# The order of VectorE's and ScalarE's work at the edges of the feed-forward stages in a two-layer transformer kernel

## The chip, the core and the metric

The kernel runs on one core of a Trainium2 chip. The metric is the device time of one execution in microseconds; several runs are made and their median is given. TensorE does the matrix products and the transposes, ScalarE (ACT) activations, casts and squares, VectorE (DVE) elementwise work and sums, SyncE (SP) issues nearly all loads, one after the other in program order. GpSimd (POOL) only makes the rotary tables at the start.

## The reference

Two layers, one sequence of 256 tokens, width 1024, float32. The conditioning vector scales, shifts and gates three sublayers per layer:

```
cond = silu(c)
for l in range(2):
    sh1, sc1, g1, ..., g3 = split(cond @ ada_w[l] + ada_b[l], 9)
    u = rms_norm(h, norm_g[l, 0]) * (1 + sc1) + sh1
    h = h + 0.5 * g1 * swiglu(u, ffn_w_in[l, 0], ffn_w_out[l, 0])
    u = rms_norm(h, norm_g[l, 1]) * (1 + sc2) + sh2
    h = h + g2 * hybrid_mixer(u, ...)
    u = rms_norm(h, norm_g[l, 2]) * (1 + sc3) + sh3
    h = h + 0.5 * g3 * swiglu(u, ffn_w_in[l, 1], ffn_w_out[l, 1])
```

`swiglu(u, w_in, w_out)` is `(silu(gate) * up) @ w_out` with `gate, up` the halves of `u @ w_in`; the inner width is 2816. The mixer is attention of three kinds on projections of `u`.

## The kernel before, in words

**Stages.** In order of time there are six: for each layer `l` a feed-forward stage `f = 0`, the mixer, and a feed-forward stage `f = 1`. All engines' programs are written out by hand in that order and tied by semaphores; no engine reorders its own work.

**A feed-forward stage** runs over `NB = 11` blocks of 256 inner columns. Block `b` needs a `wide` tile (gate and up weights, 2 MB, four loads of 512 KB; a half of k each for two of them, so that parts `c = 0, 1` need the first half and `c = 2, 3` the second) and a `tall` tile (the rows of `w_out`, one load of 1 MB). Two slots of each exist. Products are made in a split of float32 into a rounded high part and the rest: ScalarE casts `wide` to `wh` in four pieces (`round_wide`, line 953) and `tall` to `th` in two (`round_tall`, line 960); VectorE subtracts to get `wlo` (`rest_wide`, line 1320) and `tlo` (`rest_tall`, line 1349). TensorE makes gate and up (`gate_up_first`, line 564, for block 0; `gate_up`, lines 581 to 583, for the others), ScalarE the SiLU `fs` (line 987), VectorE the product `fa` (line 1418), TensorE turns `fa` (`turn_f`, line 593), ScalarE rounds it to `fh` (line 965), VectorE makes the rest `fl` (`rest_f`, line 1355), and TensorE adds block `b` to the output (`down`, lines 602 to 606). The order on TensorE is: product of block 0; then for each block `b` the product of `b` and the down product of `b - 1`, with `turn_f(0)` in the middle of product 1, `turn_f(1)` and `turn_f(10)` in the middle of the down product of the block before; last the down product of block 10. After it VectorE adds the result to `h` in four quarters (`residual`, lines 1342 and 1343), ScalarE squares `h`, VectorE makes the scale of the norm and the scaled rows `hs` (line 1248), TensorE turns them (line 544), and VectorE modulates them (`modulate`, line 1256).

Within a stage ScalarE does in block `b`: `round_f(b - 1)`, the four casts of block `b + 1`'s `wide` tile, the two casts of block `b`'s `tall` tile, SiLU of block `b`. VectorE does: `rest_f(b - 1)`, the four splits of `b + 1`, a conditioning step, the two `tall` splits of `b`, `fa`, in the last three blocks sums for the modulation (`mod_round`), another conditioning step. In the last block of layer 0's stage `f = 1` the casts and splits of block `b + 1` are those of layer 1's first block.

**Conditioning.** The product `cond @ ada_w` of later sublayers is made on VectorE during the feed-forward stages, in steps (`ada_step`, lines 1329 and 1331) that multiply a 1 MB piece of `ada_w` by one value per partition and add it to `acc` or `accm`. Stage `f = 0` has 24 pieces; `F0_PIECES` says which pieces belong to which block. Pieces 16 to 23 fill `accm`, which the mixer's score steps use from their fourth on. Two slots hold the pieces: the load of a piece waits until the piece two before it has been used (`fill_ada`, line 366).

**SP's queue.** For each block SP issues the two halves of `wide` of block `b + 2`, with the block's first and second conditioning piece after the first and the second half, then the `tall` load of block `b + 1` (line 359), then further pieces of the block. After the stage come the mixer's loads (`fill_wide`, line 351): two loads of 832 KB for the first projection (`F_LAT`), then those of the second (`F_CMPIN`), both into slots that are free once the last two blocks' products are done; the later ones wait for projections.

```
if n >= 2:
    sp.wait_ge(ada_used, n - 1)
sp.dma_start(ada[:, n % 2, 0:width], src).then_inc(ada_in[n % 2], 16)
```

**The mixer's start.** TensorE turns sums into gate rows (line 631), turns the scaled rows, waits for both loads of `F_LAT` and projects (line 686). VectorE scales, modulates, adds the gate rows (`gate_part`, line 1220), and goes on with the latent norms (line 1461), which need the projection.

Of the kernel before, what the change touches and what calls it, by code (L numbers as in the profile page):

```python
# [89 lines left out]
ADAW = 2 * DM  # L90
ADA_F0, ADA_F1 = 3 * KD, 2 * KD
ADA_L = ADA_F0 + ADA_F1
F0_PIECES = [(0, 1), (2, 3), (4, 5), (6, 7), (8, 9), (10, 11), (12, 13), (14, 15, 16), (17, 18), (19, 20, 21), (22, 23)]
ROUNDS = (6, 6)
ROUND_AT = {NPAIR - 3: (0, 1), NPAIR - 2: (2, 3), NPAIR - 1: (4, 5)}
NB = NPAIR
# [5 lines left out]
def hybrid_kernel(nc, x, c, positions, ada_w, ada_b, norm_g, ffn_w_in, ffn_w_out, w_in, w_out,  # L102
                  a_sinks, a_qk_g, b_q_lat_g, b_kv_lat_g, b_w_uq, b_w_ukv, b_qk_nope_g, b_qk_rope_g,
                  c_qk_g, c_cmp_pe, c_cmp_w1, c_cmp_w2, c_gate_w, c_gate_b, consts, out):
    with ExitStack() as ctx:
# [149 lines left out]
        def wide_at(l, n):  # L255

            pieces = [1 if WIDE_M <= m < WIDE_B else 2 for m in range(WIDE)]
            return 16 * (l * sum(pieces[n % 2::2]) + sum(pieces[n % 2:n + 1:2]))
# [13 lines left out]
        def gu_bank(b, t):  # L272

            return 6 + t if b == 1 else t
# [9 lines left out]
        def u_at(l, j, k):  # L284

            return 20 * l + (0, 8, 12)[j] + k + 1
# [59 lines left out]
        def _(sp):  # L346
# [45 lines left out]
            def ada_f0(l, n):  # L392

                k, e = (n // 2, n % 2) if n < 2 * KD else (n - 2 * KD, 2)
                fill_ada(ada_at(l, 0, n), ADAW, ada_w[l, k * P:(k + 1) * P, ADAW * (e + 1):ADAW * (e + 2)])
# [12 lines left out]
            def ffn(l, f):  # L408
# [6 lines left out]
                for b in range(NB):  # L415
                    for c in range(2):
                        if b + 2 < NB:
                            ffn_wide(l, f, b + 2, c)
                        if f == 0:
                            for n in F0_PIECES[b][c:c + 1]:  # L420
                                ada_f0(l, n)
# [4 lines left out]
                    if f == 0:  # L426
                        for n in F0_PIECES[b][2:]:
                            ada_f0(l, n)
# [473 lines left out]
        def _(act):  # L902
# [44 lines left out]
            def round_wide(l, f, b, c):  # L947

                n = (WIDE_A, WIDE_B)[f] + b
                if c % 2 == 0:  # L950
                    act.wait_ge(wide_in[n % 2][c // 2], wide_at(l, n))
                raw = wide[:, n % 2, :].rearrange("p (e k n) -> p e k n", e=2, k=KD)[:, :, 2 * c:2 * c + 2, :]
                nc.scalar.copy(wh[:, (n + 1) % 2, :, 2 * c:2 * c + 2, :], raw).then_inc(wh_ready, 1)  # L953

            def round_tall(l, j, m):

                n = (TALL_A, TALL_M, TALL_B)[j] + m // 2
                if m % 2 == 0:
                    tall_wait(act, l, n)
                nc.scalar.copy(th[:, n % 2, m % 2, :], tall[:, n % 2, m % 2 * DM:(m % 2 + 1) * DM]).then_inc(th_ready, 1)  # L960

            def round_f(l, f, b):

                act.wait_ge(ft_ready, ff_at(l, f, b))
                nc.scalar.copy(fh[b % 2][:, :, :].rearrange("p a n -> p (a n)"), ps[:, 2, :]).then_inc(fh_s, 1)  # L965

            def ffn(l, f, last=False):
                if l or f:
                    squares(l, 2 * f)
                    round_u(l, 2 * f)  # L970
                else:
                    for c in range(4):
                        round_wide(l, f, 0, c)
                        round_u(l, 0, range(2 * c, 2 * c + 2))
                for b in range(NB):
                    if b:
                        round_f(l, f, b - 1)
                    for c in range(4):
                        if b + 1 < NB:
                            round_wide(l, f, b + 1, c)  # L980
                        elif f == 1 and not last:
                            round_wide(l + 1, 0, 0, c)
                    for a in range(2):
                        round_tall(l, 2 * f, 2 * b + a)
                    act.wait_ge(gu_ready, gu_at(l, f, b, 1))
                    for t in range(NT):
                        A(fs[:, t, :], ps[:, gu_bank(b, t), 0:SEQ], ACT.Silu).then_inc(silu_ready, 1)  # L987
                round_f(l, f, NB - 1)

            def copy_proj(l, chunk):  # L990
                fill = CHUNKS[chunk]
# [166 lines left out]
        def _(dve):  # L1158
# [59 lines left out]
            def gate_part(slot, hf, bank):  # L1218
                g = grow[:, slot, hf * 512:(hf + 1) * 512]
                return tt(g, ps[:, bank, :], g, ALU.add)  # L1220
# [93 lines left out]
            def rest_wide(l, f, b, c):  # L1314

                n = (WIDE_A, WIDE_B)[f] + b
                ks = slice(2 * c, 2 * c + 2)
                raw = wide[:, n % 2, :].rearrange("p (e k n) -> p e k n", e=2, k=KD)[:, :, ks, :]
                dve.wait_ge(wh_ready, ff_at(l, f, b, c, 4))
                tt(wlo[:, n % 2, :, ks, :], raw, wh[:, (n + 1) % 2, :, ks, :].bitcast(F32), ALU.subtract)\  # L1320
                    .then_inc(wl_ready, 1)
# [23 lines left out]
            def rest_tall(l, j, m):  # L1345

                n = (TALL_A, TALL_M, TALL_B)[j] + m // 2
                dve.wait_ge(th_ready, rows_at(l, j, m))
                tt(tlo[:, n % 2, m % 2, :], tall[:, n % 2, m % 2 * DM:(m % 2 + 1) * DM],  # L1349
                   th[:, n % 2, m % 2, :].bitcast(F32), ALU.subtract).then_inc(tl_ready, 1)  # L1350
# [7 lines left out]
            def ada_step(l, f, n):  # L1358

                if f == 0:  # L1360
                    k, part = (n // 2, acc[:, n % 2 * ADAW:(n % 2 + 1) * ADAW]) if n < 2 * KD else (n - 2 * KD, accm[:, :])
                    ada_sum(l, 0, n, k, part, ADAW)
                elif l == DEPTH - 1:
                    if n % 2 == 0:
                        ada_sum(l, 1, n // 2, n // 2, acc[:, 0:DM], DM)
                elif n % 2 == 0:
                    ada_sum(l, 1, n, n // 2, acc[:, 0:DM], DM)
                else:
                    ada_sum(l, 1, n, n // 2, acc[:, DM:3 * DM], ADAW)
                if n == 2 * KD - 1:  # L1370
                    V.memset(small[:, 0:1], 0.0).then_inc(acc_ready, 1)
                elif n == 3 * KD - 1:
                    V.memset(small[:, 1:2], 0.0).then_inc(accm_ready, 1)
# [15 lines left out]
            def ffn(l, f, last=False):  # L1389
                j = 2 * f  # L1390
                rounds = 2 if last else ROUNDS[f]
                pieces = F0_PIECES if f == 0 else [(2 * b, 2 * b + 1) for b in range(KD)] + [()] * 3
                if l or f:
                    scale_rows(l, j)
                modulate(l, j, uf, range(4))
                if not (l or f):
                    for c in range(4):
                        rest_wide(l, f, 0, c)
                for k in range(KD):
                    dve.wait_ge(u_ready, u_at(l, j, k))  # L1400
                    tt(ul[:, k, :], uf[:, k, :], uh[:, k, :].bitcast(F32), ALU.subtract).then_inc(ul_ready, 1)

                for b in range(NB):
                    if b:
                        rest_f(l, f, b - 1)
                    for c in range(4):
                        if b + 1 < NB:
                            rest_wide(l, f, b + 1, c)
                        elif f == 1 and not last:
                            rest_wide(l + 1, 0, 0, c)  # L1410
                    if b:
                        for n in pieces[b - 1][1:]:
                            ada_step(l, f, n)
                    for a in range(2):
                        rest_tall(l, j, 2 * b + a)
                    for t in range(NT):
                        dve.wait_ge(silu_ready, ff_at(l, f, b, t, 2))
                        tt(fa[:, t, :], fs[:, t, :], ps[:, gu_bank(b, t), SEQ:2 * SEQ], ALU.mult).then_inc(fa_s, 1)
                    for r in ROUND_AT.get(b, ()):
                        if r < rounds:  # L1420
                            mod_round(l, f, r)
                    for n in pieces[b][0:1]:
                        ada_step(l, f, n)
                rest_f(l, f, NB - 1)
                for n in pieces[NB - 1][1:]:
                    ada_step(l, f, n)
                if f == 0:

                    V.tensor_copy(latg[:, 0:2], vt[:, 0, bass.ds(l * 2 + 56, 2)])
                    V.tensor_copy(pe2[:, :], vt[:, 0, bass.ds(l * 32 + 62, 32)])  # L1430
                    V.tensor_copy(latg[:, 2:3], vt[:, 0, bass.ds(l + 60, 1)]).then_inc(mod_lat, 1)
                    dve.wait_ge(mod_lat, l + 1)
                residual(l, j)
# [15 lines left out]
            def mixer(l):  # L1449
                scale_rows(l, 1)  # L1450
                modulate(l, 1, u, (0, 2))
                for hf in range(2):
                    dve.wait_ge(mod_ps, rounds_at(l, 0, ROUNDS[0] + hf))
                    gate_part(1, hf, 2 + hf).then_inc(mod_red, 1)
                dve.wait_ge(s_small, (l + 1) * 160)

                copied(l, 0)
# [231 lines left out]
```

## Time and profile before

| | |
|---|---|
| median of 3 runs | 1285.21 us (1284.4 to 1289.14) |
| profiled execution, its own time | 1286.14 us |
| its span, first to last instruction | 1284.3 us |
| mean granted TensorE clock | 0.953 of full |
| busy: TensorE, VectorE, ScalarE | 92%, 68%, 36% of the span |
| DMA | 253.70 MB, mean 198 GB/s |

How to read it: a span is divided into instructions of the engines. Times in rows are microseconds from the span's start unless they say ns. A timeline row has start, duration, engine, line, operation, out<-in; a bracket at its end gives the idle time of the engine before it and what ended it. PE is TensorE's matmul, PEld its weight load, SPq is SP's sequencer, whose rows are DMA issues. L1418 is line 1418 of the kernel. The granted clock is a share of 2.4 GHz; 0.50 is 1.2 GHz.

### The profile page before, as it was taken

The page shows a single profiled execution, that of the slowest core. Times are in us where ns is not written, and L with a number is a line of the kernel's source. Part 1 is how long each engine was busy: PE and PEld are TensorE (multiplying, and loading weights), DVE is VectorE, ACT ScalarE, POOL GpSimd, SP SyncE. Part 2 cuts the span into 40 slices and gives each one's busy share as a digit, 9 for nine tenths or more (in the row PEclk, how much of TensorE's full clock was granted, in tenths as well). Part 3 has the DMA queues.
Part 4 walks back from the last instruction along what each step waited for, and adds up shares of the span by engine and source line. Part 5 has one row for each costly group of instructions (what it writes and reads, how often), then busy time and mean ns, then how long its engine had stood idle before and what let it go on. Part 6 is the DMA issues. An engine that isn't in the chain of part 4 may idle for free.

```text
span 1284.3 us, 13525 instructions
## 1 busy us (share of the span) xinstructions
PE 1186.2 (92%) x5163; PEld 886.8 (69%) x5163; DVE 868.9 (68%) x1579; ACT 467.5 (36%) x833; POOL 25.9 (2%) x30
## 2 busy tenths in 40 slices
PE   3889999899899988999967999998998998999998
PEld 2668888556565576888846888885565655788887
DVE  6877787738676676777367777766576677745553
ACT  2434443111255453344234443421113454534441
POOL 6100000000000000000000000000000000000000
PEclk9989999997879998999989999999987999999999
DMA  9898896455401038877446888962752001576641
GB/s 356 289 328 307 314 337 252 150 131 196 132 1 66 34 127 300 293 271 266 131 135 240 307 320 314 358 243 56 188 195 68 33 34 33 199 244 228 213 147 66
DMA packets 153461, 253.70 MB, mean 198 GB/s; under 512 B 9639, under 2 KB 128053, under 8 KB 145205
## 3 DMA queue, kind: packets, MB, share of 16 engines
q1 hardware_dynamic: 152692, 251.53, 57.0%
q10 hardware_dynamic: 704, 1.30, 0.3%
q8 instruction: 41, 0.67, 0.2%
q14 instruction: 24, 0.19, 0.0%
HBM read 251.76 MB, written 1.05 MB: 197 GB/s over the span
## 4 chain that ended last, share of the span: by engine, by line
PE 80%; DVE 11%; DMA 5%; SPq 1%; ACT 1%; issue 1%; DVEq 0%
PE ps L581 10%; PE ps L583 10%; PE ps L582 10%; PE ps L686 10%; PE ps L602 7%; PE ps L606 7%; PE ps L604 7%; DMA tall<-in_ffn_w_out_dram 4%; PE ps L564 4%; PE ps L731 2%; PE ps L796 2%; PE ps L593 2%; PE ps L706 1%; PE ps L705 1%; PE ps L695 1%; DVE h L1343 1%
## 5 line engine op out<-in xcount | busy, mean ns | idle before, releaser
L581 PE MATMUL ps<-wh,uh 128*128 128x512 f32 x640 | 252.6, 395 | 0.0
L583 PE MATMUL ps<-wlo,uh 128*128 128x512 f32 x640 | 249.6, 390 | 0.0
L582 PE MATMUL ps<-wh,ul 128*128 128x512 f32 x640 | 249.2, 389 | 0.0
L1320 DVE TENSOR_TENSOR wlo<-wide,wh 128x1024 fp32r<-128x1024 f32 x176 | 204.5, 1220 | 18.7 <-ACT wh L953 18.7
L953 ACT CAST wh<-wide 128x1024 fp32r<-128x1024 f32 x176 | 173.2, 1050 | 33.5 <-DMA wide<-in_ffn_w_in_dram 33.5
L602 PE MATMUL ps<-th,fh 128*128 128x512 f32 x352 | 144.9, 412 | 10.4 <-DVE fl L1355 10.4
L606 PE MATMUL ps<-tlo,fh 128*128 128x512 f32 x352 | 141.4, 402 | 0.0
L604 PE MATMUL ps<-th,fl 128*128 128x512 f32 x352 | 141.4, 402 | 0.0
L1349 DVE TENSOR_TENSOR tlo<-tall,th 128x1024 fp32r<-128x1024 f32 x104 | 123.3, 1221 | 22.9 <-ACT th L960 22.0
L583 PEld LDWEIGHTS ps<-wlo,uh 128*128 128x128 f32 x640 | 120.1, 188 | 25.6
L582 PEld LDWEIGHTS ps<-wh,ul 128*128 128x128 f32 x640 | 120.3, 188 | 24.1
L581 PEld LDWEIGHTS ps<-wh,uh 128*128 128x128 f32 x640 | 120.2, 188 | 23.9
L960 ACT CAST th<-tall 128x1024 fp32r<-128x1024 f32 x104 | 104.7, 1048 | 85.0 <-DMA tall<-in_ffn_w_out_dram 84.9
L686 PE MATMUL ps<-wide,u 128*128 128x512 f32 (+2 forms) x320 | 126.1, 554 | 0.0
L1331 DVE SCALAR_TENSOR_TENSOR acc<-ada,cond,acc 128x2048 f32<-128x2048 f32 (+1 forms) x49 | 100.2, 2044 | 31.8 <-DMA ada<-in_ada_w_dram 31.6
L965 ACT CAST fh<-ps 128x512 fp32r<-128x512 f32 x44 | 25.8, 587 | 218.8 <-PE ps L593 218.8
L686 PEld LDWEIGHTS ps<-wide,u 128*128 128x128 f32 x320 | 61.4, 194 | 59.5 <-issue 54.1
L602 PEld LDWEIGHTS ps<-th,fh 128*128 128x128 f32 x352 | 69.2, 197 | 26.1 <-issue 12.0
L604 PEld LDWEIGHTS ps<-th,fl 128*128 128x128 f32 x352 | 69.0, 196 | 15.2 <-issue 1.0
L606 PEld LDWEIGHTS ps<-tlo,fh 128*128 128x128 f32 x352 | 68.7, 195 | 15.0
L1355 DVE TENSOR_TENSOR fl<-ps,fh 128x512 fp32r<-128x512 f32 x44 | 30.4, 691 | 67.9 <-ACT fh L965 67.3
L987 ACT ACTIVATE fs<-ps 128x256 f32<-128x256 f32 x88 | 28.9, 380 | 120.6 <-PE ps L583 113.3
(255 smaller groups left out, 1366.6 us busy)
## 6 DMA issues: line engine op xcount, KB each, us to landing
wide<-in_ffn_w_in_dram SPq DMA_DIRECT2D x176, 512.0 KB, 5.0
ada<-in_ada_w_dram SPq DMA_DIRECT2D x60, 1024.0 KB, 7.8
tall<-in_ffn_w_out_dram SPq DMA_DIRECT2D x44, 1024.0 KB, 6.5
wide<-in_w_in_dram SPq DMA_DIRECT2D x14, 1024.0 KB, 7.8
tall<-in_w_out_dram SPq DMA_DIRECT2D x8, 1024.0 KB, 7.3
ada<-in_ada_w_dram SPq DMA_DIRECT2D x16, 512.0 KB, 5.8
wide<-in_c_cmp_w_dram SPq DMA_DIRECT2D x4, 1024.0 KB, 10.3
wide<-in_w_in_dram SPq DMA_DIRECT2D x4, 832.0 KB, 7.9
```

Of the source, the lines that this page charges most:

```text
L581: mm(o, uh[:, k, rows_], wh[:, hsl, :, k, :], start=(k == 0), stop=False, skip_group_check=True)
L582: mm(o, ul[:, k, rows_], wh[:, hsl, :, k, :], start=False, stop=False, skip_group_check=True)
L583: i = mm(o, uh[:, k, rows_], wlo[:, s, :, k, :], start=False, stop=(k == KD - 1), skip_group_check=True)
L602: mm(y[:, t, hf, :], hi[:, toks], th[:, slot, a, cols], start=(first and x == 0), stop=False, skip_group_check=True)
L604: mm(y[:, t, hf, :], lo[:, toks], th[:, slot, a, cols], start=False, stop=False, skip_group_check=True)
L606: i = mm(y[:, t, hf, :], hi[:, toks], tlo[:, slot, a, cols], start=False, stop=(last and x == len(rows) - 1), skip_group_check=True)
L686: i = mm(ps[:, banks + t, 0:width], u[:, k, t * P:(t + 1) * P], wv[:, k, :], start=(k == 0), stop=(k == KD - 1))
L953: nc.scalar.copy(wh[:, (n + 1) % 2, :, 2 * c:2 * c + 2, :], raw).then_inc(wh_ready, 1)
L960: nc.scalar.copy(th[:, n % 2, m % 2, :], tall[:, n % 2, m % 2 * DM:(m % 2 + 1) * DM]).then_inc(th_ready, 1)
L1320: tt(wlo[:, n % 2, :, ks, :], raw, wh[:, (n + 1) % 2, :, ks, :].bitcast(F32), ALU.subtract)\
L1331: stt(part, piece, cond[:, k:k + 1], part, ALU.mult, ALU.add).then_inc(ada_used, 1)
L1349: tt(tlo[:, n % 2, m % 2, :], tall[:, n % 2, m % 2 * DM:(m % 2 + 1) * DM], th[:, n % 2, m % 2, :].bitcast(F32), ALU.subtract).then_inc(tl_ ...
```

## The change

Four things change; nothing is computed differently.

1. In block 0 of every feed-forward stage ScalarE does SiLU before the two `tall` casts. VectorE does two of the four splits of block 1, then `fa`, then the other two splits and the two `tall` splits.
2. In the last block of layer 0's stage `f = 1` ScalarE's casts of layer 1's first `wide` tile move behind `round_f` of that block. VectorE's splits of it move: two behind `rest_f`, ahead of the residual, and two into layer 1's stage, between modulation and the split of `u`.
3. In the last block of a stage VectorE does no conditioning step behind the sums or behind `rest_f`.
4. `F0_PIECES` gives piece 21 to block 10 with 22 and 23, and VectorE does these three steps in the mixer, behind the gate parts. SP goes through the same list when it issues loads.

```
-F0_PIECES = [(0, 1), (2, 3), (4, 5), (6, 7), (8, 9), (10, 11), (12, 13), (14, 15, 16), (17, 18), (19, 20, 21), (22, 23)]
+F0_PIECES = [(0, 1), (2, 3), (4, 5), (6, 7), (8, 9), (10, 11), (12, 13), (14, 15, 16), (17, 18), (19, 20), (21, 22, 23)]
...
                     if b:
                         round_f(l, f, b - 1)
-                    for c in range(4):
-                        if b + 1 < NB:
+                    if b + 1 < NB:
+                        for c in range(4):
                             round_wide(l, f, b + 1, c)
-                        elif f == 1 and not last:
-                            round_wide(l + 1, 0, 0, c)
-                    for a in range(2):
-                        round_tall(l, 2 * f, 2 * b + a)
+                    if b:
+                        for a in range(2):
+                            round_tall(l, 2 * f, 2 * b + a)
                     act.wait_ge(gu_ready, gu_at(l, f, b, 1))
                     for t in range(NT):
                         A(fs[:, t, :], ps[:, gu_bank(b, t), 0:SEQ], ACT.Silu).then_inc(silu_ready, 1)
+                    if b == 0:
+                        for a in range(2):
+                            round_tall(l, 2 * f, a)
                 round_f(l, f, NB - 1)
+                if f == 1 and not last:
+                    for c in range(4):
+                        round_wide(l + 1, 0, 0, c)
...
                 modulate(l, j, uf, range(4))
-                if not (l or f):
-                    for c in range(4):
+                if f == 0:
+                    for c in range(2 if l else 0, 4):
                         rest_wide(l, f, 0, c)
...
                     if b:
                         rest_f(l, f, b - 1)
-                    for c in range(4):
-                        if b + 1 < NB:
+                    if b + 1 < NB:
+                        for c in range(4 if b else 2):
                             rest_wide(l, f, b + 1, c)
-                        elif f == 1 and not last:
-                            rest_wide(l + 1, 0, 0, c)
                     if b:
                         for n in pieces[b - 1][1:]:
                             ada_step(l, f, n)
-                    for a in range(2):
-                        rest_tall(l, j, 2 * b + a)
+                        for a in range(2):
+                            rest_tall(l, j, 2 * b + a)
...
+                    if b == 0:
+                        for c in range(2, 4):
+                            rest_wide(l, f, b + 1, c)
+                        for a in range(2):
+                            rest_tall(l, j, a)
...
-                    for n in pieces[b][0:1]:
-                        ada_step(l, f, n)
+                    if b < NB - 1:
+                        for n in pieces[b][0:1]:
+                            ada_step(l, f, n)
                 rest_f(l, f, NB - 1)
-                for n in pieces[NB - 1][1:]:
-                    ada_step(l, f, n)
+                if f == 1 and not last:
+                    for c in range(2):
+                        rest_wide(l + 1, 0, 0, c)
...
                     gate_part(1, hf, 2 + hf).then_inc(mod_red, 1)
+                for n in F0_PIECES[NB - 1]:
+                    ada_step(l, 0, n)
                 dve.wait_ge(s_small, (l + 1) * 160)
```

## Rows read from the trace of the kernel before

**Rows 1.** The page's head and its part 1, first line

```profile
span 1284.3 us, 13525 instructions
...
PE 1186.2 (92%) x5163; PEld 886.8 (69%) x5163; DVE 868.9 (68%) x1579; ACT 467.5 (36%) x833; POOL 25.9 (2%) x30
```

**Rows 2.** The page's part 4, the chain that ended last, by engine

```profile
PE 80%; DVE 11%; DMA 5%; SPq 1%; ACT 1%; issue 1%; DVEq 0%
```

**Rows 3.** The list of waits: waiter, releaser: total us, times, longest us

```profile
PE ps L593 <- DVE fa L1418: 29.4, 5, 7.4
...
PE ps L602 <- DVE fl L1355: 10.4, 3, 4.3
```

**Rows 4.** Timeline, blocks 0 and 1 of layer 0's second feed-forward stage

```profile
472.27 0.43 SPq L359 DMA_DIRECT2D tall<-in_ffn_w_out_dram  x1
...
474.35 0.60 PE L593 MATMUL ps<-cst,fa 128*128 128x128 f32 x4
...
485.43 1.99 ACT L960 CAST th<-tall 128x1024 fp32r<-128x1024 f32 x2 [4.18 <-DMA tall<-in_ffn_w_out_dram]
...
487.33 0.65 ACT L987 ACTIVATE fs<-ps 128x256 f32<-128x256 f32 x2
...
489.33 1.11 PE L593 MATMUL ps<-cst,fa 128*128 128x128 f32 x4 [6.18 <-DVE fa L1418]
```

**Rows 5.** Timeline, last block of layer 0's first feed-forward stage

```profile
224.50 2.35 DVE L1331 SCALAR_TENSOR_TENSOR accm<-ada,cond,accm 128x2048 f32<-128x2048 f32 x1 [2.04 <-DMA ada<-in_ada_w_dram]
...
230.83 0.60 PE L593 MATMUL ps<-cst,fa 128*128 128x128 f32 x4
...
234.67 0.69 DVE L1215 TENSOR_REDUCE msum<-ps 128x4 f32<-128x512 f32 x1 [2.95 <-PE ps L627]
...
235.69 2.35 DVE L1331 SCALAR_TENSOR_TENSOR accm<-ada,cond,accm 128x2048 f32<-128x2048 f32 x1
...
238.91 0.47 PE L602 MATMUL ps<-th,fh 128*128 128x512 f32 x1 [4.27 <-DVE fl L1355]
```

**Rows 6.** Timelines of ScalarE, TensorE and VectorE, end of layer 0's second feed-forward stage

```profile
643.68 2.00 ACT L953 CAST wh<-wide 128x1024 fp32r<-128x1024 f32 x2 [11.73 <-DMA wide<-in_ffn_w_in_dram]
...
652.76 1.11 PE L593 MATMUL ps<-cst,fa 128*128 128x128 f32 x4 [7.35 <-DVE fa L1418]
...
658.32 0.69 DVE L1215 TENSOR_REDUCE msum<-ps 128x4 f32<-128x512 f32 x1 [4.69 <-PE ps L627]
...
660.17 0.47 PE L602 MATMUL ps<-th,fh 128*128 128x512 f32 x1 [1.89 <-DVE fl L1355]
...
661.92 0.69 DVE L1342 SCALAR_TENSOR_TENSOR sq<-ps,grow 128x512 f32<-128x512 f32 x1 [1.89 <-PE ps L606]
...
666.65 0.69 DVE L1343 TENSOR_TENSOR h<-h,sq 128x512 f32<-128x512 f32 x1
```

**Rows 7.** Timelines of VectorE and TensorE, end of stage one and layer 0's mixer start

```profile
246.98 0.69 DVE L1343 TENSOR_TENSOR h<-h,sq 128x512 f32<-128x512 f32 x1
...
254.43 1.28 DVE L1220 TENSOR_TENSOR grow<-ps,grow 128x512 f32<-128x512 f32 x2
...
253.38 19.95 PE L686 MATMUL ps<-wide,u 128*128 128x416 f32 x64
```

**Rows 8.** SP's timeline at 227 us, and a load's size and us to landing

```profile
226.88 0.33 SPq L366 DMA_DIRECT2D ada<-in_ada_w_dram  x1
...
227.73 0.58 SPq L351 DMA_DIRECT2D wide<-in_w_in_dram  x1
...
wide<-in_w_in_dram SPq DMA_DIRECT2D x1, 832.0 KB, 8.9
```

**Rows 9.** Stretches: length, busy us of each engine, granted clock, DMA share, GB/s

```profile
73.84:79.51 5.67, 5.67 (x16) 4.56 (x17) 4.36 (x4) 3.60 (x5) 0.00 (x0) 0.50 1.04 374
...
489.33:492.52 3.19, 3.19 (x10) 2.66 (x11) 2.73 (x4) 2.04 (x3) 0.00 (x0) 0.50 1.10 408
...
297.97:311.60 13.63, 13.63 (x56) 11.52 (x56) 12.40 (x45) 1.94 (x6) 0.00 (x0) 0.50 0.39 121
```

## The prediction, made before the changed kernel was run

> **What bounds the kernel now.** The page's head gives the span and TensorE's busy time: 92% of the span [rows 1]; the chain that ended last lies on TensorE for 80% and on VectorE for 11% [rows 2]. So a change must shorten TensorE's idle times or the half-clock stretches behind them; work of other engines counts only where TensorE waits for it. The list of waits gives the two idle groups near the edited code [rows 3]: five waits of the transposes of `fa` for VectorE (29.4 us) and three of the down product for `fl` (10.4 us). The timelines say where they stand: four of the five in the second block of a feed-forward stage, the fifth and longest in the last block of layer 0's second stage; the three for `fl` after the last block of the first three stages.
>
> A second block [rows 4]: `fa` of block 0 is no problem (its transpose at 474.35 waits for nothing). The second `tall` load is issued at 472.27 and cast at 485.43, SiLU of block 1 stands behind that cast on ScalarE, the product behind that on VectorE, and TensorE waits 6.18 us. The end of stage one [rows 5]: VectorE ends the mod sums at about 235.7, runs a conditioning step of 2.35 us, only then makes `fl`, and TensorE has waited 4.27 us. The end of layer 0's second stage [rows 6]: ScalarE waits 11.73 us for layer 1's first `wide` load, with SiLU and `fa` of block 10 behind it; TensorE stands 7.35 us.
>
> **The change, part by part.** The sum is made against the profiled execution, 1286.14 us (span 1284.3 [rows 1] and 1.84 around it); that is 0.93 over the median of the runs, 1285.21.
>
> *First blocks.* SiLU and `fa` of block 0 move ahead of the `tall` cast and split, and two `wide` splits of block 1 move behind `fa`. TensorE never waited for `fa` of block 0 [rows 4]. The moved `wide` splits are needed only behind that transpose, by block 1's second half of k, and cost 2 x 1.2 us; the `tall` splits only by the down product, half a product later. In block 1 the order stays cast, SiLU, and the load is issued after the same product as before. Cost and gain 0; were the cover too short, the later splits would show as TensorE waits of 1 to 2 us. In layer 1's first stage two more splits stand between `uf` and `ul`; `ul` is wanted by the last third of the first product, and two splits are shorter than its first two thirds, so 0 too.
>
> *End of the first stage, both layers.* Without the conditioning step `fl` comes 2.38 us sooner. The wait falls from 4.27 to 1.89, which is what the end of layer 0's second stage already has, at 660.17 [rows 6], without a conditioning step. There the time from the down product's start to the end of the last addition to `h` is 666.65 + 0.69 - 660.17 = 7.17 us; here it is 246.98 + 0.69 - 238.91 = 8.76 [rows 5, 7], with TensorE at half clock. With the short wait I take 7.17: `h` ends 2.38 + 1.59 = 3.97 us sooner. If the clock still falls it is 2.38; if no wait were left, 5.9.
>
> *End of layer 0's second stage.* SiLU no longer stands behind the load, so the 7.35 us go, and the half-clock stretch behind them: from the transpose to the second mod sum it is 658.32 - 652.76 = 5.56 us [rows 6] against 234.67 - 230.83 = 3.84 at full clock [rows 5]. That is 9.07. But two splits of layer 1 now stand between `fl` and the residual: from 660.17 at most two of about 1.2 us, to 662.4, where the residual began at 661.92. Cost 0.5. Gain 8.6; bounds 6.9 (clock not won) and 9.1. Their input is there: layer 1's first half lands by 643.7, when the cast began [rows 6], and the casts would run at about 647.
>
> *The conditioning pieces and SP's queue.* The same list drives SP. Pieces 21 and 22 are now issued in block 10, and piece 23 after them waits, by the two-slot rule, until VectorE has done step 21. The trace shows that rule at work: step 21 ends at 224.50 + 2.35 = 226.85 [rows 5], and piece 23 is issued at 226.88 [rows 8]. The mixer's first projection loads stand right behind it on SP; the second of them, issued at 227.73, lands 8.9 us later, at 236.63, hence 9.75 us after piece 23's issue [rows 8]. Today that is 17 us before TensorE wants them, at 253.38 [rows 7]. In the changed kernel step 21 runs in the mixer, behind the gate sums, and SP stands in front of piece 23 until then. The gate sums end at 254.43 + 1.28 = 255.71 [rows 7], less 3.97 is 251.74; step 21 ends at 254.1; the loads land at 254.1 + 9.75 = 263.9. TensorE, ready at 253.38 - 3.97 = 249.4, waits 14.5 us, and starts its first projection 10.5 us later than today. Behind that load are the second projection's, landing some 3 us after, before the first projection is done; everything later in the mixer waits for projections, so the whole mixer moves by 10.5. On VectorE step 23 waits for its piece, and behind it stand the latent norms, which need the first projection anyway: steps 22 and 23 lie inside TensorE's wait. Layer 1 repeats it: 21.0 us together. If only the loads' own 8.9 us counted, it is 0.9 less each. The Trainium skill ("DMA: Bandwidth & Descriptors", Anatomy of one DMA) fits a transfer as 2.0 us plus its bytes over 436 GB/s. By it the three loads' 2,752 KB would take 8.5 us, an estimate, where the rows have 9.75; the total would be 2.5 us lower; the measured value is kept.
>
> *The clock after that wait.* No row shows a 14 us wait here. The five waits of TensorE for `fa` [rows 3] are followed by stretches at half clock, 1.2 for 2.4 GHz, of 3.19 to 5.67 us [rows 9]; half of that is lost, 1.6 to 2.8, and I take 2.2 per layer: 4.4. Far above lies a stretch of 13.63 us [rows 9], which follows no wait.
>
> Sum: -8.6 + 21.0 + 4.4 = +16.8 us, the 3.97 being inside the 10.5. 1286.14 + 16.8 = 1302.9; less the 0.93, a median of **1302**. What is late next: nothing else in the mixer, since DMA is nearly idle there.
>
> **The rivals.**
> *First blocks pay after all (faster).* If the edit freed block 1's transposes, four waits, 29.4 - 7.35 = 22 us, would go, and four half-clock stretches of 2.2: 31 us, giving 1271. For it: they are TensorE's largest waits near the edit. Against: the wait is block 1's, behind a load whose issue and cast keep their places [rows 4]. It decides from 17 us won there. 0.04.
> *The queue does not hold the mixer's loads (faster; the change does not do what its list says).* Then only gains are left: 2 x 3.97 + 8.6 = 16.5, giving 1269. For it: today the loads come 17 us early. Against: SP issued piece 23 within 0.03 us of step 21's end [rows 5, 8], and the loads follow it in program order. 0.03.
> *The hold costs half* (loads landing about 5 us sooner than worked out): within 0.5%, about 1288. No row lands so fast: 8.9 us for the last load alone. 0.04.
> *The clock stays low through the first projection*, as in the 13.63 us stretch: 6.8 instead of 2.2, twice, +9.2: 1311. For it: the wait is twice as long as the longest of those five [rows 3]. Against: all five waits are followed by 5.67 us or less. 0.11.
> *The forecast*: 0.78.
>
> **How the numbers follow.** The forecast's own unknowns: the clock after the wait -1.2 to +1.2 for both layers, the landing -1.8, the stage ends' clock +3.2 if not won, layer 0's second stage -0.5 to +1.7, and the runs of before spread from 1284.4 to 1289.14. Below that is 1302 - 1.2 - 1.8 - 0.5 - 0.8 = 1297.7, above it 1302 + 1.2 + 3.2 + 1.7 + 3.9 = 1312, which takes in the low-clock case: the range is 1297 to 1312. It leaves out the three rivals that come out lower, 0.11. A measurement of this kernel can tell 0.5%, 6.4 us, from no change. Slower by more: forecast and low clock, 0.89; within: 0.04; faster: 0.07.
>
> **What would show it.** Right: per layer one long wait of SP on VectorE before a conditioning load, from block 10 until the mixer's gate sums are made; TensorE idle some 14 us before each mixer's first projection, released by the `wide` load, with half clock after; the wait of `fa` down from five to four (22 us) and that of `fl` from 10.4 to three times 1.9; ScalarE's 11.73 us wait gone from the last block. Wrong: first projections that start at about 249 and 881 less the shift; or second blocks without their wait of about 6 us.

## The result, and the profile after

The changed kernel takes 1304.99 us, the median of three runs (1299.88 to 1307.19), against 1285.21. The ratio to the kernel before is 1.0138, with a 95% interval of 1.0081 to 1.0195: slower, by 20 us by the medians and by 18 by the ratio, which here and below is taken over all runs and not from the two medians. The profiled execution took 1307.19 us, the longest of the three.

Head of the page, TensorE's line and the chain by engine, of the changed kernel:

```profile
span 1305.4 us, 13525 instructions
...
PE 1192.3 (91%) x5163; PEld 891.6 (68%) x5163; DVE 869.4 (67%) x1579; ACT 467.9 (36%) x833; POOL 25.9 (2%) x30
...
PE 79%; DVE 10%; DMA 6%; SPq 2%; issue 1%; ACT 1%; DVEq 0%; ACTq 0%
```

The number of instructions is that of [rows 1]. TensorE is busy 6.1 us longer for the same matmuls, so more of them ran at half clock, and the other 15 us of the longer span are idle time. The chain has gained DMA and SP's sequencer where it lost TensorE and VectorE [rows 2].

The list of waits of the changed kernel (waiter, releaser: total us, times, longest us), TensorE's lines:

```profile
PE ps L686 <- issue: 28.7, 2, 14.3
...
PE ps L593 <- DVE fa L1421: 21.3, 4, 7.4
...
PE ps L602 <- DVE fl L1360: 5.7, 3, 1.9
```

The last two answer to [rows 3]: the wait for `fa` has lost its fifth occurrence, the other four stand; that for `fl` is three times 1.9. New is the first line: before each mixer's first projection TensorE stands 14.3 us. The releaser "issue" means that the profile names none; the timeline and the landing of the loads, further down, say what it was. SP's own waits, of the kernel before, then of the changed one:

```profile
SPq L366 <- DVE accm L1331: 40.6, 10, 7.2
```

```profile
SPq L366 <- DVE accm L1336: 98.2, 10, 32.8
```

Ten waits of SP for conditioning steps stand in both; together they grew by 57.6 us, and the longest is 32.8 us instead of 7.2. Where it ends, in the timeline of layer 0's mixer:

```profile
252.10 1.28 DVE L1225 TENSOR_TENSOR grow<-ps,grow 128x512 f32<-128x512 f32 x2
253.30 4.73 DVE L1336 SCALAR_TENSOR_TENSOR accm<-ada,cond,accm 128x2048 f32<-128x2048 f32 x2
255.68 0.33 SPq L366 DMA_DIRECT2D ada<-in_ada_w_dram  x1
256.05 7.10 SPq L351 DMA_DIRECT2D wide<-in_w_in_dram  x4
260.73 2.35 DVE L1336 SCALAR_TENSOR_TENSOR accm<-ada,cond,accm 128x2048 f32<-128x2048 f32 x1 [2.69 <-DMA ada<-in_ada_w_dram]
263.15 0.06 DVE L1378 MEMSET small<- 128x1 f32 x1
...
265.56 1.03 PE L686 MATMUL ps<-wide,u 128*128 128x416 f32 x1 [14.35 <-issue]
```

Read it downwards: the gate sums, then step 21 (the first half of the 4.73 us row), then at once piece 23's load, then the four projection loads that stood behind it since the last block, and 9.9 us after piece 23's issue the projection. VectorE has ended all three steps by then: step 23 is the row at 260.73, and ends at 263.08. In the kernel before those loads were issued from 227 us on, and the projection began at 253.38 [rows 7, 8].

After the wait the clock is low. Stretches of the changed kernel (length, busy us of each engine, granted clock, DMA share, GB/s):

```profile
236.75:240.16 3.41, 3.41 (x9) 2.63 (x9) 0.69 (x1) 0.00 (x0) 0.00 (x0) 0.50 0.00 0
265.56:270.88 5.32, 5.32 (x8) 2.83 (x9) 0.00 (x0) 0.00 (x0) 0.00 (x0) 0.50 0.67 181
677.07:680.48 3.41, 3.41 (x13) 3.02 (x12) 3.41 (x9) 2.61 (x7) 0.00 (x0) 0.50 0.00 0
903.78:909.17 5.39, 5.39 (x8) 2.84 (x9) 0.00 (x0) 0.00 (x0) 0.00 (x0) 0.50 0.67 184
```

The second and fourth stand behind the two waits. The first lies in the last down product of layer 0's first stage, the third in the transposes and the first matmuls of layer 1's first stage; they come up again below.

What was won stands at the end of layer 0's second stage, [rows 6] before. ScalarE's timeline there, in the changed kernel:

```profile
655.98 0.66 ACT L986 ACTIVATE fs<-ps 128x256 f32<-128x256 f32 x2 [4.74 <-PE ps L583]
659.58 0.59 ACT L965 CAST fh<-ps 128x512 fp32r<-128x512 f32 x1 [2.94 <-PE ps L593]
660.07 3.89 ACT L953 CAST wh<-wide 128x1024 fp32r<-128x1024 f32 x4
```

SiLU waits for the product and nothing else; layer 1's casts come after `fh` and find their load there.

Where the time went is easiest seen by the length of each sublayer, from the end of one residual (the fourth addition to `h`) to the end of the next, in us of the profiled executions. For layer 0's mixer, the row that ends it before (the one that starts it is the first of [rows 7]), then the two rows of the changed kernel:

```profile
449.95 0.69 DVE L1343 TENSOR_TENSOR h<-h,sq 128x512 f32<-128x512 f32 x1
```

```profile
244.65 0.69 DVE L1348 TENSOR_TENSOR h<-h,sq 128x512 f32<-128x512 f32 x1
464.21 0.69 DVE L1348 TENSOR_TENSOR h<-h,sq 128x512 f32<-128x512 f32 x1
```

| | layer 0, f=0 | mixer | f=1 | layer 1, f=0 | mixer | f=1 |
|---|---|---|---|---|---|---|
| before | 247.68 | 202.97 | 216.70 | 212.19 | 202.67 | 199.71 |
| changed | 245.34 | 219.55 | 207.17 | 211.52 | 219.62 | 199.75 |
| difference | -2.33 | +16.59 | -9.53 | -0.67 | +16.95 | +0.03 |

They add up to +21.04, the difference of the spans (1305.39 and 1284.35 before rounding). Two mixers lose 33.6 us, the stages win 12.5.

### The profile page after: what moved, and what is told of

It is laid out like the page before. It is cut to its first block, busy times and chain, and to the rows that moved or that the text cites. A ratio compares the mean times of both kernels' runs of the same rounds, so it can differ in the third digit from the quotient of the medians.

```text
span 1305.4 us, 13525 instructions
## 1 busy us (share of the span) xinstructions
PE 1192.3 (91%) x5163; PEld 891.6 (68%) x5163; DVE 869.4 (67%) x1579; ACT 467.9 (36%) x833; POOL 25.9 (2%) x30
## 4 chain that ended last, share of the span: by engine, by line
PE 79%; DVE 10%; DMA 6%; SPq 2%; issue 1%; ACT 1%; DVEq 0%; ACTq 0%
PE ps L581 10%; PE ps L583 10%; PE ps L582 10%; PE ps L686 10%; PE ps L602 7%; PE ps L604 7%; PE ps L606 7%; DMA tall<-in_ffn_w_out_dram 4%; PE ps L564 4%; PE ps L796 2%; PE ps L731 2%; PE ps L593 2%; PE ps L706 1%; PE ps L705 1%; DVE h L1348 1%
## 5 line engine op out<-in xcount | busy, mean ns | idle before, releaser
L686 PE MATMUL ps<-wide,u 128*128 128x512 f32 (+2 forms) x320 | 130.0, 567 | 28.7 <-issue 28.7
L582 PEld LDWEIGHTS ps<-wh,ul 128*128 128x128 f32 x640 | 120.3, 188 | 24.1
L1421 DVE TENSOR_TENSOR fa<-fs,ps 128x256 f32<-128x256 f32 x88 | 33.1, 417 | 69.9 <-ACT fs L986 69.9
## 6 DMA issues: line engine op xcount, KB each, us to landing
wide<-in_c_cmp_w_dram SPq DMA_DIRECT2D x4, 1024.0 KB, 10.4
```

The source lines that it names most:

```text
L582: mm(o, ul[:, k, rows_], wh[:, hsl, :, k, :], start=False, stop=False, skip_group_check=True)
L686: i = mm(ps[:, banks + t, 0:width], u[:, k, t * P:(t + 1) * P], wv[:, k, :], start=(k == 0), stop=(k == KD - 1))
```

## The experiments

The theory was that SP's queue makes the loss: piece 23's load waits for a step that now lies in the mixer, and the mixer's first loads stand behind it. The rivals were that VectorE's three steps are themselves what lengthens the mixer, and that the new orders of the blocks make a loss. Four kernels were made to tell these apart.

**The old list alone** (`e1_keep21`).

```diff
-... (17, 18), (19, 20), (21, 22, 23)]
+... (17, 18), (19, 20, 21), (22, 23)]
```

> The changed kernel with the old list of pieces: piece 21 stays in block 9/10, steps 22 and 23 stay in the mixer. Theory (queue): piece 23's load no longer waits for a step of the mixer, so the mixer's loads are issued in the last block again; the 16.6 and 17.0 us by which the two mixers grew go, and only the gains are left (2.3 at the end of stage one, 9.5 at the end of layer 0's second stage, 0.7 to 2.4 in layer 1's first): about 1272 us, SP's longest wait for a conditioning step under 8 us, no wait of TensorE before the first projection. Rival (VectorE's work in the mixer): two of three steps still stand in the mixer, so two thirds of the mixers' growth stay: about 1294 us.

Measured: 1269.04 us, ratio 0.9865 to the kernel before (0.985 to 0.988). The mixers are 202.08 and 202.78 us long, TensorE has no wait before the projection, and SP's issues are back in the last block:

```profile
227.66 0.33 SPq L366 DMA_DIRECT2D ada<-in_ada_w_dram  x1
228.03 7.05 SPq L351 DMA_DIRECT2D wide<-in_w_in_dram  x4
```

One step moved back across the stage's end is worth 36 us. Two steps in the mixer cost nothing here: behind them VectorE still idles 4.88 us until the first half of the projection is out and the latent norms can begin.

**All three steps in the mixer, but the load in another place of SP's order** (`e4_load_last`).

```diff
                         for n in F0_PIECES[b][2:]:
-                            ada_f0(l, n)
+                            if n != 3 * KD - 1:
+                                ada_f0(l, n)
...
                           (gu_ready, gu_at(l, 0, NB - 1, 1)))
+                ada_f0(l, 3 * KD - 1)
                 n += 1
```

> The changed kernel with all three steps in the mixer, but SP issues piece 23's load behind the loads of the first two projections instead of ahead of them. Theory (queue): the mixer's loads are issued in the last block, SP's long wait for step 21 stands behind them and holds nothing that is needed before the first projection is done: about 1272 us, as with the old list. Rival (VectorE's work in the mixer): nothing is gained against the changed kernel, 1300 to 1307 us.

Measured: 1269.44 us, ratio 0.9872 (0.9856 to 0.9889), mixers of 202.88 and 202.37 us. This is the sharpest of the four: VectorE's program is that of the changed kernel, and SP still waits long for the steps, up to 24.1 us at a time, but nothing needed soon stands behind:

```profile
SPq L366 <- DVE accm L1338: 80.3, 10, 24.1
```

So the rival of VectorE's work falls, and the length of a wait on SP does not tell its cost by itself; what is queued behind it does.

**The conditioning part on the kernel before** (`e2_only_pieces`). The edit is the change's list, its missing steps in the last block, and its three steps in the mixer.

> The kernel before with the conditioning part of the change alone (new list, three steps in the mixer, none behind the last block). Theory (queue): both mixers grow by 16.6 to 17.0 us as in the changed kernel, both first stages gain 2.3: 1285.2 + 33.6 - 4.7 = about 1314 us. Rival (the loss comes from the new order of the blocks, and the pieces cost nothing): 1280 to 1285 us.

Measured: 1312.44 us, ratio 1.0205 (1.019 to 1.022); mixers +17.09 and +17.22, the first stages -3.70 and -4.40, where 2.3 each was expected. The whole loss is in this part.

**The change without the conditioning part** (`e3_no_pieces`).

> The changed kernel without the conditioning part (old list, steps where they were). Theory: the order of the first blocks gives nothing, the end of layer 0's second stage gives 9.5 us: about 1276 us, the waits of TensorE for fl back at 10.4 us. Rival (the block orders bring the loss): 1300 us or more.

Measured: 1276.18 us, ratio 0.9926 (0.991 to 0.9942), layer 0's second stage -9.07 us, `fl` waits at 10.4 us as before. In its profiled execution, the longest of its four (1278.89 us), layer 1's first stage is 2.16 us longer; a half-clock stretch of 3.41 us (662.79 to 666.20) lies in that stage's transposes and first matmuls, where the kernel before has none. The two halves add up: +27.1 and -9.1 on 1285.32 make 1303.3, where the changed kernel has 1304.99.

**Block 0's order on the kernel before** (`e5_block0_only`), which parts what the first blocks give from what the end of layer 0's second stage gives:

```diff
-                    for a in range(2):
-                        round_tall(l, 2 * f, 2 * b + a)
+                    if b:
+                        for a in range(2):
+                            round_tall(l, 2 * f, 2 * b + a)
...
+                    if b == 0:
+                        for a in range(2):
+                            round_tall(l, 2 * f, a)
```

(the same on VectorE, with two `wide` splits behind `fa`)

> The kernel before with the new order in block 0 alone. Theory: TensorE never waited for fa of block 0, and the wait for fa of block 1 stands behind the second tall load, whose issue and cast keep their places: no difference, 1283 to 1287 us, four waits for fa of about 22 us in the second blocks as before. Rival (the first blocks pay): the waits of the second blocks get shorter, up to 31 us gained, 1255 to 1275 us.

Measured: 1285.97 against 1286.19 us, ratio 1.0004 (0.9995 to 1.0013): no difference. The transpose of block 1 still waits behind the second `tall` load, in this kernel's timeline:

```profile
470.56 0.75 DVE L1422 TENSOR_TENSOR fa<-fs,ps 128x256 f32<-128x256 f32 x2 [5.04 <-ACT fs L988]
...
473.59 0.43 SPq L359 DMA_DIRECT2D tall<-in_ffn_w_out_dram  x1
...
475.39 0.60 PE L593 MATMUL ps<-cst,fa 128*128 128x128 f32 x4
...
485.99 1.99 ACT L960 CAST th<-tall 128x1024 fp32r<-128x1024 f32 x2 [3.85 <-DMA tall<-in_ffn_w_out_dram]
...
489.89 1.11 PE L593 MATMUL ps<-cst,fa 128*128 128x128 f32 x4 [5.69 <-DVE fa L1422]
```

The transpose at 475.39, block 0's, waits for nothing, the one at 489.89 for 5.69 us, as in [rows 4]. Together with the run of the change without its conditioning part, this puts the 9 us of that kernel at the end of layer 0's second stage.

**TensorE kept at work in the wait** (`e7_warm`), for the size of the clock's term. Only matmuls of zeros are added, into a bank that nothing reads before it is written again.

```diff
                 turn_rows(l, 1)
+                for _ in range(60):
+                    mm(ps[:, 1, :], zb[:, 0:P], zb[:, :], start=True, stop=True)
                 project(l, F_LAT, 416, 0)
```

> The changed kernel with 60 matmuls of zeros, 128x512 in bf16, between the turned rows and the first projection, some 13 us of TensorE's 14.3 us wait. Theory: the wait itself stays, but TensorE goes into the projection at the full clock, so each mixer is shorter by half of the 5.3 us stretch at half clock: 219.6 to 216.9 us each, about 1299 us. Rival (the half clock belongs to the projection, not to the idle time before it): mixers of 219.6 us and 1300 to 1307 us.

Measured: 1297.82 us, ratio to the kernel before 1.0097 (1.0083 to 1.011); mixers of 217.23 and 217.21 us. Layer 0's projection starts where it did and runs at full clock:

```profile
265.47:270.80 5.33, 5.33 (x16) 2.94 (x17) 0.00 (x0) 0.00 (x0) 0.00 (x0) 1.00 0.67 183
```

In the changed kernel the same stretch held 8 matmuls, here 16. The clock's share of each mixer's loss is thus 2.3 to 2.4 us, and the wait's the other 14.3 and 14.5. The profiled execution is 9.4 us shorter than the changed kernel's, of which 4.7 stand in the mixers; another 4.2 stand in layer 1's first stage, which this edit does not touch, and where the two half-clock stretches of 3.41 us that the changed kernel has there (677.07 and 875.04) are missing. No run shows that this part is an effect of the matmuls.

**The first blocks where the wait is** (`e8_block1_too`). If the wait is block 1's, the new order should be given to block 1. On the kernel with the old list:

```diff
-                    if b:
+                    if b > 1:
                         for a in range(2):
                             round_tall(l, 2 * f, 2 * b + a)
...
-                    if b == 0:
+                    if b <= 1:
                         for a in range(2):
-                            round_tall(l, 2 * f, a)
+                            round_tall(l, 2 * f, 2 * b + a)
```

(the same on VectorE, with block 1's conditioning step behind `fa` too)

> The changed kernel with the old list (e1_keep21), and block 0's new order given to block 1 as well: SiLU ahead of the tall casts, fa ahead of two wide splits, the conditioning step and the tall splits. Theory: this is where the first blocks' wait stands; the four waits for fa of 22 us go, with the half-clock stretches behind them, some 2 us each: 1269 - 22 - 9 = about 1238 us. Rival (the tall load is needed then anyway): TensorE waits in the next down product for the tall split instead, 1260 to 1270 us.

Measured: 1245.16 us, ratio 0.9686 (0.9673 to 0.9699). In its list of waits the line of `fa` is nearly gone; first that of the old-list kernel, then this one's:

```profile
PE ps L593 <- DVE fa L1421: 21.7, 4, 7.2
```

```profile
PE ps L593 <- DVE fa L1421: 2.9, 4, 0.9
```

Against the old list alone that is 23.9 us, where 31 were expected; the rival would have kept it at 1260 or more, and the down products' wait for the tall split is 0.8 us in both lists. By stages it is 5.6, 8.3, 7.0 and 4.2 us. The waits gave 18.8 us of the 22, so about 5 are left for the clock, where 9 were expected. The last stage gained least because its wait was only 2.3 us in the old-list kernel. In the first stage the clock fell for 3.41 us behind the 1.88 us wait at its end (230.43 to 233.84), which it did not do in the old-list kernel's profiled execution.

**`fl` ahead of the second sum** (`e9_fl_first`), on top of that:

```diff
                     for r in ROUND_AT.get(b, ()):
+                        if r == 5:
+                            rest_f(l, f, b)
                         if r < rounds:
                             mod_round(l, f, r)
```

(`rest_f` behind the loop goes, and TensorE waits for the second sum before it uses its bank again in the mixer)

> e8_block1_too with fl of the last block made ahead of the second mod sum and the modulation it feeds, not behind them. Theory: the 1.89 us waits of the last down product go at the end of three stages, and the clock has no such gap to fall in: 5.7 to 10 us less than e8_block1_too, about 1231 us. Rival (the modulation is then late for the next stage): no more than 2 us less than e8_block1_too.

Measured: 1237.56 us, ratio 0.963 (0.9615 to 0.9645), 7.6 us less, inside the 5.7 to 10; the 1231 was counted from the 1238 expected of the kernel below it. No wait for `fl` is left. VectorE's timeline at the end of stage one, in this kernel:

```profile
224.96 0.69 DVE L1361 TENSOR_TENSOR fl<-ps,fh 128x512 fp32r<-128x512 f32 x1 [0.37 <-ACT fh L966]
227.52 0.69 DVE L1221 TENSOR_REDUCE msum<-ps 128x4 f32<-128x512 f32 x1 [1.87 <-PE ps L627]
```

`fl` is now made while TensorE still works on block 9, and the sum follows it. Where the gain lies is less clear than its size. In the profiled executions it is 4.3 us in the first stage, 0.9 in layer 0's second and nothing in layer 1's first, though a wait of 1.88 us went from each; the two mixers, where the edit adds only a wait, are 1.6 and 2.1 us shorter, with their first long half-clock stretch at 10.24 us instead of 13.65. A half-clock stretch of 6.83 us at the start of layer 1 (637.57 to 644.40) is new. This kernel is the best of all: the gains of the change, without its loss, and with its first-block idea put one block later.

## Why the prediction was right, point by point

**First blocks: 0.** Right; 1.0004 for that part alone. The reading that decided it was to look which block's transpose waits, not which code is edited.

**End of the first stage: -3.97 each.** Only half right. The wait fell to 1.89 as worked out; the timeline of the changed kernel has

```profile
236.57 0.61 PE L602 MATMUL ps<-th,fh 128*128 128x512 f32 x1 [1.89 <-DVE fl L1360]
```

but the granted clock is 0.50 from 236.75 on, and stage one gained 2.33, the step's lower bound of 2.38. "With the short wait I take 7.17" assumed that the clock does not fall behind a 1.89 us wait. In the profiled executions with the old list, with the load last, and with the conditioning part alone, it did not, and the stage gained 3.3 to 4.4. Layer 1's first stage gained 0.67 in the changed kernel and 4.0 to 4.4 in those three; in the changed kernel the clock fell behind the wait at its end too (875.04 to 878.45), and another half-clock stretch (677.07 to 680.48) lay at its start, for which the prediction has no term.

**End of layer 0's second stage: -8.6.** It measured -9.53, and -9.07 without the conditioning part. The 7.35 us wait and the half clock behind it went, as worked out; the two splits between `fl` and the residual did push the residual, which starts 2.03 us after the down product against 1.75 before [rows 6], 0.3 us where 0.5 was taken:

```profile
664.64 0.47 PE L602 MATMUL ps<-th,fh 128*128 128x512 f32 x1 [1.89 <-DVE fl L1360]
```

```profile
664.41 2.35 DVE L1325 TENSOR_TENSOR wlo<-wide,wh 128x1024 fp32r<-128x1024 f32 x2
666.67 0.68 DVE L1347 SCALAR_TENSOR_TENSOR sq<-ps,grow 128x512 f32<-128x512 f32 x1
```

**The queue: +10.5 each.** The mechanism was right in each step: SP held from block 10 to step 21, the issue 0.03 us after step 21's end, and TensorE waiting 14.35 us, where 14.5 were expected. The second projection load of the changed kernel, issued at 256.52:

```profile
wide<-in_w_in_dram SPq DMA_DIRECT2D x1, 832.0 KB, 8.9
```

From piece 23's issue at 255.68 that is 9.74 us, where 9.75 came out of the kernel before; it landed at 256.52 + 8.9 = 265.42, and the projection began at 265.56. The Trainium skill ("DMA: Bandwidth & Descriptors", Anatomy of one DMA) fits a single DMA of GpSimd's path as 2.0 us plus its bytes over 436 GB/s; these are three loads that SP issued one behind the other. For their 2.75 million bytes the fit gives 8.3 us, an estimate, and not the 8.5 of the prediction; the trace agrees with neither, and the measured value, which the sum went by, stands. The projection started 12.2 us later than before, not 10.5, because `h` was ready only 2.33 us sooner and not 3.97.

**The clock after the wait: +2.2 each.** Stretches of 5.32 and 5.39 us at half clock, near the upper end of the 3.19 to 5.67 that were read; half is 2.7, and the run with matmuls in the wait gave 2.3 to 2.4 back. The rival of a clock that stays low was sized by a stretch of 13.63 us; the kernel before has a longer one in each mixer, of 20.48 us (345.75 to 366.23 in layer 0), and the changed kernel still has both.

**The sum.** Mixers were expected at 10.5 + 3.97 + 2.2 = 16.7 longer each; they are 16.6 and 17.0 longer. Nearly all of the miss, in the profiled execution 1307.19 against 1302.9, is in the two first stages: 1.6 and 3.3 us less won, 0.9 more won in layer 0's second stage. The median missed by 3.0, 1304.99 against 1302; no profile shows where. How near it came is in part luck: the sum takes the clock at both stages' ends as won, which only its range leaves open, and the three runs of the changed kernel lie 7.3 us apart. Of the rivals, that the first blocks pay and that the queue holds nothing are refuted by the runs of block 0 alone and of the moved load; that the hold costs half, by the wait of 14.35 us; the clock that stays low through the whole first projection did not occur.

## What to carry to other kernels

A list that is read by two engines orders both: moving a compute step later also moves the point at which its buffer is free, and every load behind the next user of that buffer in the issuing engine's program waits with it. So before moving a step, follow its buffer to the load that reuses it, and see what stands behind that load; the cure here was to move the load, or one step, and not all of the work. And when a reorder is meant to remove a wait, find in the timeline the very instruction that waits: here the same edit was worth nothing in block 0 and 24 us in block 1.

## What was not expected of the hardware

The clock did not answer alike to alike waits. Behind the same 1.89 us wait at the end of stage one the granted clock was 0.50 for 3.41 us in the changed kernel, and 1.00 in the profiled execution of the kernel with the old list, over as long a stretch:

```profile
237.21:240.62 3.41, 3.41 (x15) 2.86 (x16) 1.70 (x5) 0.22 (x1) 0.00 (x0) 1.00 1.15 321
```

In one execution of the changed kernel it fell behind the waits at 236.57 and 874.83, and not behind the one at 664.64. The profiles of all ten kernels have 21 such waits for `fl` of 1.88 or 1.89 us; behind 5 of them the clock was at half for 3.41 us, behind 16 it stayed full. Each such stretch is worth some 1.7 us, an estimate: half its length. The spread of the changed kernel's runs goes with the clock: the mean granted clock was 0.942, 0.944 and 0.949 in the runs of 1307.19, 1304.99 and 1299.88 us. By these means 75.7 and 66.2 us of full clock were not granted in the longest and the shortest (an estimate: the span times what the clock lacks to 1), 9.5 us apart, where the times are 7.3 apart. Which stretches differ stays open, as only one of the three has a profile. And 60 matmuls of zeros were enough to hold the full clock, with a wait of 1.44 us left behind them.
